# Ten output weight blocks by way of a bf16 copy in DRAM, projection banks emptied first, and the decay tables as a unit of their own

**Profiler page.** How to read it: one execution, slowest core, us unless ns; L and a number is a source line. 1 busy time by engine, 2 the same in 40 slices (tenths; PEclk the granted TensorE clock), 3 DMA queues, 4 the chain that set the end, 5 groups by cost and what they waited for, 6 DMA issues and landing times.

```text
span 1709.7 us, 31962 instructions; the slowest of 8 cores (1682.9 to 1709.7 us)
## 1 busy us (share of the span) xinstructions
PE 1644.7 (96%) x9108; PEld 803.3 (47%) x9108; DVE 1138.4 (67%) x2341; ACT 857.6 (50%) x1979; POOL 866.2 (51%) x1379
## 2 busy tenths in 40 slices
PE   6999889999999999999999999999899999999997
PEld 2444445554454445544544454454445544444443
DVE  2567657777776887787768677767677665444444
ACT  2767656665566666666665665666566620000000
POOL 3265555655565666565655555556566533222221
PEclk9999989999999999999999999999999999999999
DMA  9976783382248224522642373139465876544421
GB/s 150 152 102 118 120 124 86 78 145 63 56 86 131 63 70 98 116 71 63 123 82 64 75 131 71 54 75 141 98 122 113 185 197 199 138 139 136 135 93 74
DMA packets 180218, 185.30 MB, mean 108 GB/s; under 512 B 118668, under 2 KB 136844, under 8 KB 175820
## 3 DMA queue, kind: packets, MB, share of 16 engines
q1 hardware_dynamic: 162620, 120.07, 29.3%
q0 software_dynamic: 17424, 63.18, 23.3%
HBM read 193.50 MB, written 34.60 MB: 133 GB/s over the span
## 4 chain that ended last, share of the span: by engine, by line
PE 84%; DMA 10%; issue 2%; DVE 1%; ACT 1%; POOL 1%; SPq 0%; DVEq 0%; ACTq 0%; another core or an unknown queue 0%; POOLq 0%
PE bank L536 84%; DMA rowb<-arowd 4%; DMA btok<-BT 3%; DMA xq<-xT 3%; DMA slab<-w_out 1%; DMA xtok<-xsf 0%; ACT L547 0%; DVE acc L569 0%; ACT dec L547 0%; POOL xq L597 0%; POOL slab L597 0%; DVE BT L569 0%; DVE xt L569 0%; DVE xsf L569 0%; SPq L595 0%
## 5 line engine op out<-in xcount | busy, mean ns | idle before, releaser
L536 PE MATMUL bank<-xq,slab 128*128 128x512 bf16 x3072 | 731.8, 381 | 5.3 <-DMA slab<-wpack 2.7
L536 PE MATMUL bank<-slab,xq 128*128 128x512 bf16 x2048 | 482.1, 380 | 0.6 <-DMA slab<-wpack 0.6
L536 PEld LDWEIGHTS bank<-xq,slab 128*128 128x128 bf16 x3072 | 293.3, 98 | 312.5 <-issue 15.2
L569 DVE SCALAR_TENSOR_TENSOR acc<-u,cst,acc 128x512 f32<-128x512 f32 x384 | 317.6, 832 | 40.0 <-ACT acc L547 18.5
L536 PEld LDWEIGHTS bank<-slab,xq 128*128 128x128 bf16 x2048 | 198.3, 98 | 215.0 <-issue 3.2
L547 ACT ACTIVATE dec<-rowb,nb 128x128 bf16<-128x128 f32 x512 | 201.8, 397 | 48.5 <-PE bank L536 26.6
L547 ACT ACT_TABLE_LOAD x18 | 23.1, 1283 | 316.5 <-DVE mv L1135 308.7
L547 ACT ACTIVATE P<-bank,boff 128x512 bf16<-128x512 f32 x192 | 131.2, 683 | 78.0 <-PE bank L536 76.8
L536 PE MATMUL bank<-wo,mTa 128*128 128x512 bf16 x704 | 163.4, 379 | 0.0
L558 POOL TENSOR_TENSOR xdd<-xtok,dtde 128x256 bf16<-128x256 bf16 x120 | 82.9, 693 | 128.7 <-PE bank L536 85.9
L569 DVE SCALAR_TENSOR_TENSOR xt<-xt,bank 128x512 f32<-128x512 f32 x64 | 43.8, 685 | 138.5 <-PE bank L536 138.3
(11 more groups left out here) (108 smaller groups left out, 2245.6 us busy)
## 6 DMA issues: line engine op xcount, KB each, us to landing
slab<-wpack POOLq DMA_DIRECT2D x80, 512.0 KB, 7.4
rowb<-arowd SPq DMA_DIRECT2D x128, 256.0 KB, 3.5
xt<-x_tok SPq DMA_DIRECT2D x16, 1024.0 KB, 5.6
out<-xt SPq DMA_DIRECT2D x15, 1024.0 KB, 4.0
xq<-xT POOLq DMA_DIRECT2D x16, 512.0 KB, 26.5
gbc<-growd SPq DMA_DIRECT2D x32, 256.0 KB, 4.1
mixd<-yn SPq DMA_DIRECT2D x128, 64.0 KB, 2.0
slab<-w_out POOLq DMA_DIRECT2D x13, 512.0 KB, 10.4
```

The source lines that it names most:

```text
L536: fns.append(lambda e, o=o, a=a, b=b, s=s, t=t: e.matmul(o, a, b, start=s, stop=t))
L569: return p.op("dve", [lambda e: e.scalar_tensor_tensor(out=o, in0=a, scalar=s, in1=b, op0=op0, op1=op1)], dve_us(n, nptr) + (0.12 if nptr ...
```

**Starting point.**

| what | value |
|---|---|
| time, median of 3 runs | 1702.08 us (1698.3 to 1717.66) |
| profiled execution | 1711.28 us, span 1709.7 us (core 1, the slowest) |
| spans of the eight cores in it | 1689.7, 1709.7, 1683.7, 1692.5, 1683.1, 1696.1, 1692.3, 1682.9 us |
| TensorE busy on core 1 | 1644.7 us, 96% of the span |
| VectorE, ScalarE, GpSimd busy on core 1 | 1138.4, 857.6, 866.2 us |
| TensorE waiting for the transposed B (btok) | 14.5 us on core 1, 4.7 on core 5, none listed on cores 2 and 3 |

**Task.**

```python
proj = x @ w_in                                   # (b, 2048, 10280)
q, k, v, f_logit, z_att, z_ssd, xbc, dt_raw = jnp.split(proj, ...)
log_f = log_sigmoid(f_logit + b_forget)           # F = cumsum(log_f)
att = fox_attention(q, k, v, log_f)               # softmax(q k / sqrt(d) + F[t] - F[s]), causal
att = att * silu(z_att)
xs, Bm, Cm = jnp.split(silu(causal_depthwise_conv(xbc, conv_w, conv_b)), ...)
dt = softplus(dt_raw + dt_bias)
y = ssd_chunked(xs, dt, -exp(a_log), Bm, Cm) + d_skip * xs    # chunks of 128, states carried on
y = gated_group_rmsnorm(y, z_ssd, ssd_norm_w)
h = concatenate([att, y]) @ w_out                 # (2048, 3072) @ (3072, 2048)
out = layer_norm(alpha * x + h, ln_g, ln_b)
```

**Change tried.** Five edits:

1. The model of the scheduler takes the transfers xtok and btok (DMA transposes of x and B), rowb and gbc (broadcast rows) to land 6 or 3 us later than before.
2. The second head group, too, reads the single row copies; the 15 further copies are written in the second group, not in the first.
3. The second half of fdt (transposes and tables of a quarter) becomes a unit "tab", which comes four units later and uses two of the three projection banks in place of the two banks of the attention's output.
4. The evictions of projection banks get priorities about 44 us earlier, ahead of nearly all else on ScalarE and VectorE.
5. The output weight blocks 14 to 23 are cast from fp32 to a bf16 scratch in DRAM (wob) by GpSimd's queue, one in each of the steps 14 to 23; at the turn they are read from there by SyncE's queue, half the bytes and no cast.

```diff
+LATE = {"xtok": 6.0, "btok": 6.0, "rowb": 3.0, "gbc0": 3.0, "gbc1": 3.0}
...
-                o.fin = dma_free[o.eng] + 1.6
+                o.fin = dma_free[o.eng] + 1.6 + LATE.get(o.key[:4], 0.0)
...
+    wob = nc.dram_tensor("wob", [10, 128, D], BF16, kind="Internal").ap()
...
-        return (slice(0, 1), [1, 128, 512], b_row1[q]) if i == 0 else (slice(0, 16), [16, 8, 512], b_row[q])
+        return (slice(0, 1), [1, 128, 512], b_row1[q]) if i < 2 else (slice(0, 16), [16, 8, 512], b_row[q])
...
+    def prologue_tables(q, t):
...
+        B1 = PROJ[pi[0] % 3]
+        B2 = PROJ[(pi[0] + 1) % 3]
+        pi[0] += 2
...
-        p.op("pe", fns, 0.6, [bc, bs, b_idn], [bkb[PV0]], pr, tail=0.2)
-        CPY("dve", tokt[:, :, :].rearrange("p a b -> p (a b)"), banks[PV0][:, :], 512, [bkb[PV0]], [b_tokt], pr)
-        MMS([(banks[PV1][:, 0:256], idn[:, 128:256], tokt[:, :, 0:64], True, True, 256, True)], [b_tokt, b_idn],
-            [bkb[PV1]], pr)
+        p.op("pe", fns, 0.6, [bc, bs, b_idn], [bkb[B1]], pr, tail=0.2)
+        CPY("dve", tokt[:, :, :].rearrange("p a b -> p (a b)"), banks[B1][:, :], 512, [bkb[B1]], [b_tokt], pr)
+        MMS([(banks[B2][:, 0:256], idn[:, 128:256], tokt[:, :, 0:64], True, True, 256, True)], [b_tokt, b_idn],
+            [bkb[B2]], pr)
...
-        ACT(u[:, 3:515], banks[bk][:, :], AF.Copy, 512, [bkb[bk]], [bu], t)
-        ACT(a[:, :], banks[bk][:, :], AF.Identity, 512, [bkb[bk], b_c2], [ba], t, bias=cb2[:, blk:blk + 1],
+        ACT(u[:, 3:515], banks[bk][:, :], AF.Copy, 512, [bkb[bk]], [bu], t + -44)
+        ACT(a[:, :], banks[bk][:, :], AF.Identity, 512, [bkb[bk], b_c2], [ba], t + -44, bias=cb2[:, blk:blk + 1],
...
-            CPY("act", kt[:, :], banks[bk][:, :], 512, [bkb[bk]], [bk_], t + 4)
+            CPY("act", kt[:, :], banks[bk][:, :], 512, [bkb[bk]], [bk_], t + -40)
...
-            STT(GZ[r][0][:, tt, :], tz[:, 128:384], 1.0, banks[bk][:, 256:512], ALU.add, ALU.mult, 256,
-                [btz, bkb[bk]], [GZ[r][1]], t + 4)
+            STT(GZ[r][0][:, tt, :], tz[:, 128:384], 1.0, banks[bk][:, 256:512], ALU.add, ALU.mult, 256,
+                [btz, bkb[bk]], [GZ[r][1]], t + -40)
...
-    first = [("fdt", 0), ("k", 0), ("xs0", 0), ("q", 0), ("xs1", 0), ("k", 1), ("xs0", 1), ("q", 1), ("fdt", 1),
-             ("xs1", 1), ("B", 0), ("B", 1), ("C", 0), ("C", 1)]
+    first = [("fdt", 0), ("k", 0), ("xs0", 0), ("q", 0), ("xs1", 0), ("tab", 0), ("k", 1), ("xs0", 1), ("q", 1),
+             ("fdt", 1), ("xs1", 1), ("B", 0), ("B", 1), ("tab", 1), ("C", 0), ("C", 1)]
...
-                kinds = ["fdt"] + kinds
+                kinds = ["fdt"] + kinds[:4] + ["tab"] + kinds[4:]
...
-        if i == 0:
-            copy_rows(q, T[0] + 40, b_mix_att[0][q])
+        if i == 1:
+            copy_rows(q, T[0] + 40, b_mix_att[1][q])
...
+    b_wob = [Buf("wob%d" % n) for n in range(10)]
+    for n in range(10):
+        DMA("pool", [(wob[n], w_out[14 + n])], "wc%d" % (n % 2), [], [b_wob[n]], start[14 + n] + 8, 1 << 20, 200.0,
+            after=[b_mix_att[(9 + n) // 4][(9 + n) % 4]])
     for kb, (ap, buf, pr) in enumerate(homes):
-        DMA("pool", [(ap[:, :], w_out[kb])], "wo%d" % kb, [], [buf], pr, 1 << 20)
+        if kb < 14:
+            DMA("pool", [(ap[:, :], w_out[kb])], "wo%d" % kb, [], [buf], pr, 1 << 20)
+        else:
+            DMA("sp", [(ap[:, :], wob[kb - 14])], "wo%d" % kb, [b_wob[kb - 14]], [buf], pr, 1 << 19)
```

More of the change, by code:

```diff
@@ L725, in prologue_quarter @@
                     cs[32:64, :].rearrange("p (c l) -> p c l", c=4))], "row%d" % q, [bc], [b_row1[q]], pr, 81920, 30.0)
+    def prologue_tables(q, t):
+        sp_, e_, cs = [x[:, :] for x in tmps]
+        bs, be, bc = b_pt
+        pr = t - 40
+        B1 = PROJ[pi[0] % 3]
+        B2 = PROJ[(pi[0] + 1) % 3]
+        pi[0] += 2
         lst = []
@@ L732, in prologue_quarter @@
         for (c, o, src) in lst:
-            fns.append(lambda e, c=c, o=o, src=src: e.transpose(banks[PV0][:, c * 128 + o:c * 128 + o + 64],
+            fns.append(lambda e, c=c, o=o, src=src: e.transpose(banks[B1][:, c * 128 + o:c * 128 + o + 64],
                                                                 src[:, c * 128:(c + 1) * 128], idn[0:64, 0:64]))
-        p.op("pe", fns, 0.6, [bc, bs, b_idn], [bkb[PV0]], pr, tail=0.2)
-        CPY("dve", tokt[:, :, :].rearrange("p a b -> p (a b)"), banks[PV0][:, :], 512, [bkb[PV0]], [b_tokt], pr)
-        MMS([(banks[PV1][:, 0:256], idn[:, 128:256], tokt[:, :, 0:64], True, True, 256, True)], [b_tokt, b_idn],
-            [bkb[PV1]], pr)
-        ae = banks[PV1][:, 0:256].rearrange("p (c w) -> p c w", w=64)
+        p.op("pe", fns, 0.6, [bc, bs, b_idn], [bkb[B1]], pr, tail=0.2)
+        CPY("dve", tokt[:, :, :].rearrange("p a b -> p (a b)"), banks[B1][:, :], 512, [bkb[B1]], [b_tokt], pr)
+        MMS([(banks[B2][:, 0:256], idn[:, 128:256], tokt[:, :, 0:64], True, True, 256, True)], [b_tokt, b_idn],
+            [bkb[B2]], pr)
+        ae = banks[B2][:, 0:256].rearrange("p (c w) -> p c w", w=64)
         cs_ = slice(4 * q, 4 * q + 4)
@@ L744, in prologue_quarter @@
         CPY("dve", G_tok[:, cs_, :], tokt[:, :, 0:8], 32, [b_tokt], [bt], pr)
-        ACT(cd[:, cs_, :], ae[:, :, 32:64], AF.Exp, 128, [bkb[PV1]], [bt], pr)
+        ACT(cd[:, cs_, :], ae[:, :, 32:64], AF.Exp, 128, [bkb[B2]], [bt], pr)
         if q < 3:
-            CPY("dve", gref[:, q + 1, :], ae[:, 3, 0:8], 8, [bkb[PV1]], [b_tab[q + 1]], pr)
-        TT("dve", tmp2[:, :, :], ae[:, :, 32:64], at_, ALU.subtract, 128, [bkb[PV1], b_tokt], [b_tmp2], pr)
+            CPY("dve", gref[:, q + 1, :], ae[:, 3, 0:8], 8, [bkb[B2]], [b_tab[q + 1]], pr)
+        TT("dve", tmp2[:, :, :], ae[:, :, 32:64], at_, ALU.subtract, 128, [bkb[B2], b_tokt], [b_tmp2], pr)
         ACT(tmp2[:, :, :], tmp2[:, :, :], AF.Exp, 128, [], [b_tmp2], pr)
@@ L813, in do_unit @@
             prologue_quarter(q, t)
+        elif kind == "tab":
+            prologue_tables(q, t)
         elif kind in ("xs0", "xs1", "B", "C"):
@@ L842, in do_unit @@
             qt, bq = QT[r]
-            ACT(qt[:, :], banks[bk][:, :], AF.Copy, 512, [bkb[bk]], [bq], t + 4, scale=SCALE)
+            ACT(qt[:, :], banks[bk][:, :], AF.Copy, 512, [bkb[bk]], [bq], t + -40, scale=SCALE)
         else:
@@ L847, in do_unit @@
             bk = unit_tok(i, q, tt, t)
-            CPY("act", v[:, tt, 0:128], banks[bk][:, 0:128], 128, [bkb[bk]], [bv], t + 4)
+            CPY("act", v[:, tt, 0:128], banks[bk][:, 0:128], 128, [bkb[bk]], [bv], t + -40)
             tz, btz = TZ[tt % 2]
-            ACT(tz[:, :], banks[bk][:, 128:512], AF.Tanh, 384, [bkb[bk]], [btz], t + 4, scale=0.5)
+            ACT(tz[:, :], banks[bk][:, 128:512], AF.Tanh, 384, [bkb[bk]], [btz], t + -40, scale=0.5)
             STT(GZA[r][0][:, tt, :], tz[:, 0:128], 1.0, banks[bk][:, 128:256], ALU.add, ALU.mult, 128,
-                [btz, bkb[bk]], [GZA[r][1]], t + 4)
+                [btz, bkb[bk]], [GZA[r][1]], t + -40)
             STT(GZ[r][0][:, tt, :], tz[:, 128:384], 1.0, banks[bk][:, 256:512], ALU.add, ALU.mult, 256,
-                [btz, bkb[bk]], [GZ[r][1]], t + 4)
+                [btz, bkb[bk]], [GZ[r][1]], t + -40)
     pbi = [0]
@@ L1021, in due @@
         return t
-    first = [("fdt", 0), ("k", 0), ("xs0", 0), ("q", 0), ("xs1", 0), ("k", 1), ("xs0", 1), ("q", 1), ("fdt", 1),
-             ("xs1", 1), ("B", 0), ("B", 1), ("C", 0), ("C", 1)]
+    first = [("fdt", 0), ("k", 0), ("xs0", 0), ("q", 0), ("xs1", 0), ("tab", 0), ("k", 1), ("xs0", 1), ("q", 1),
+             ("fdt", 1), ("xs1", 1), ("B", 0), ("B", 1), ("tab", 1), ("C", 0), ("C", 1)]
     first += [("tok%d" % tt, q) for q in (0, 1) for tt in range(4)]
     for n, (kind, q) in enumerate(first):
-        do_unit(kind, q, 0, q, due())
+        do_unit(kind, q, 0, q, due() if kind != "tab" else T[0])
     for s in range(32):
@@ L1037, in build_program @@
             for kind in kinds:
-                t = due()
+                t = due() if kind != "tab" else T[0]
                 do_unit(kind, s, i, q, t)
```

**After the run.** The kernel now needs 0.84% less time.

| | before | after |
|---|---|---|
| median of ten runs each | 1706.88 us | 1692.63 us |
| ratio, with 95% interval | | 0.9916 [0.9892, 0.994] |
| spans of the eight cores in the profiled execution | 1682.9 to 1709.7 us, mean 1691.2 | 1676.4 to 1688.6 us, mean 1681.6 |
| TensorE waits, mean of the eight cores | 37.9 us | 31.1 us |

The kernel became 0.84% faster, 14.3 us of 1706.9.

The account below looks back on a forecast made before the run. TensorE, busy 96% of the span, was taken to bound the kernel, so only its idle time could be won. Terms of -6, -8, about -1 and +2 us summed to -13 us, 1689 us, range 1677 to 1704.

Parts of the forecast that it names:

- within 1%: Outcome for the whole kernel: time within 1% of before, chance 0.55; faster by over 1% 0.36, slower by over 1% 0.09.
- a term of 8 us: Slowest core, nearly all outside 100 to 240 us: of 14.5 us waiting for transposed B, -8 by giving TensorE other work first.
- a term of 6 us: From 100 to 240 us: free attention banks and quieter queues give back about half of 12 us, -6.
- Emptying projection banks earlier removes no wait of any size.: Early evictions of the projection banks: claimed to remove no wait of any size, with no term in the sum.
- At the turn 1 us: Slowest core's 1.4 us wait for output weights at the turn: halving the bytes gives about -1, 2 or 3 on other cores.
- The casts and the more cautious schedule: Ten casts in mid run, over queues 41% busy, and a schedule that assumes more latency: +2 us.
- The danger named for the other side: Casts and moved copies delay transposes over 6 us, steps 14 to 23 lose 2 us each, early evicting delays exponentials: about 1712 us.

**Why the prediction was right, and by which causes.**

The main cause of the measured gain is a pair of edits to the fixed order of instructions: the scheduler's model takes the transposed and broadcast operands to land 3 or 6 us later, and the evictions of the projection banks go ahead of other work. On the kernel before, the pair alone gave 0.9899 [0.9856, 0.9942], the gain of the whole change (0.9916), while either half alone gave none (1.0027 and 1.0029). The bf16 scratch, which the change is named for, is not the main cause: without it the changed kernel still had 0.9941.

The prediction was 1689 us, 13 us less than before, within a range of 1677 to 1704, and "within 1%" as the likeliest case; 1692.6 us and -0.84% were measured. That the sum came out right is in part luck. It adds up a term for each edit, and the parts do not add up that way: with the evictions back at their old priorities, which the sum held to be worth nothing, the changed kernel was 10 us slower than before, where the sum would leave 13 us of gain; without the longer landing times (a term of 8 us) it was 15 us slower, where the sum would leave 5 of gain; and with the first group as before (a term of 6 us) it was 20 us faster, where the sum would leave 7.

1. Eight us were to come from the waits for the transposed B on the slowest core (14.5 us), because a schedule that expects late transposes gives TensorE other work first. The mechanism is shown: the waits of TensorE for transposes are 3.8 us a core before and 1.0 after (here and below, means of the eight cores of a profiled execution), and in the changed kernel without the longer landing times they are 25.0 and the kernel takes 1723.5 us. They went although the worst transposes of x land later after the change (23.6 to 28.3 us on the eight cores, 7.5 to 12.1 before): the slack covers what got worse. But the longer landing times alone, on the kernel before, gave no gain (1.0027), so the term is worth what it was given only beside the early evictions.

2. "Emptying projection banks earlier removes no wait of any size." This is the step that failed. It was read from the trace of before, in which TensorE hardly waits for banks (0.7 us a core). But that trace shows the waits of the old order; with the longer landing times the order is another, and in it TensorE waits for banks: 16.3 us a core with these landing times alone, 19.9 in the changed kernel with the old priorities. The changed kernel with the old priorities was slower than the kernel before (1.006 [1.0035, 1.0086]).

3. Six us were to come from the first 240 us, by tables in other banks and quieter queues. In the whole change TensorE's busy time from 100 to 240 us rose from 124.9 to 130.3 us on the slowest cores and by 2.4 us in the mean of the eight (128.4 to 130.8). The mechanism is real on the kernel before: with the new first group and the scratch, but without the pair, TensorE was busy for 193.5 of the 200 us from 100 to 300, against 188.0 before, and its waits for P (the exponentials and their masks) fell from 9.7 to 0.7 us. But the pair of order edits alone, with the old first group, had 192.9 us there and no wait for P, so beside it nothing was left to gain: the whole change had 190.7, and with the first group put back as before the kernel was no slower (0.9885 [0.9851, 0.9918] against 0.9916). In the whole change the new first group brought a wait for VectorE to empty a bank of the attention's output (6.4 us a core; 1.3 with the first group as before), and the moved row copies brought later transposes of x.

4. At the turn 1 us was forecast on the slowest core and 2 or 3 on others. The waits for output weights were 3.1 us a core before and none after; with the scratch left out of the change they were 3.7, and the kernel was 4.3 us slower by the difference of the two ratios, whose intervals overlap. The direction and the rough size were right. The Trainium skill, "DMA: Bandwidth & Descriptors", section "SWDGE vs HWDGE vs iDMA", says that a cast during a transfer has to go through GpSimd's queue. This trace agrees as far as it goes: all ten casts into the scratch are issued by GpSimd, and the ten reads at the turn, which no longer cast, by SyncE.

5. The casts and the more cautious schedule were to cost 2 us. In the changed kernel the casts cost next to nothing: with them and without them TensorE was busy in 628.6 and 628.7 of the 630 us from 540 to 1170 (means of the eight cores). The danger named for the other side, casts and moved copies that meet the transposes, was real, and the slack kept it away: beside a cast, transposes of x that took 7.4 to 9.5 us without the casts took 17.4 to 22.9, yet from 460 to 560 us TensorE waited for a transpose only once, 2.1 us on one of the eight cores. The kernel before with the scratch and the new first group, but without the pair, was slower by 25 us (1.0147 [1.0089, 1.0204]), with 22.0 us of waits for transposes a core; the forecast had allowed for 1712 us, 10 more than before, should the delays outgrow the slack.

Some things stay open. That the pair works because slack lets projections run ahead and so fills their three banks sooner is argued from which waits come and go, not shown by a run that varies the number of banks. And each kernel here is a single order drawn by the same list scheduler: that the waits for transposes and for banks move with the edits in both settings, on top of the kernel before and inside the change, speaks against mere luck of the draw, but how much of each per mille is luck was not tried. The effects were not simply additive either: each half of the pair alone cost 0.3% on the kernel before, but took off 0.6 to 0.9% when it was added to the scratch and the first group (1.0147 to 1.0060 and 1.0087). Whether the casts or the moved copies cost more in the kernel without the pair was not run.

**What to carry to other kernels.**

In a kernel whose engines follow a fixed order, the waits in a trace belong to that order: an edit that looks useless because its wait is not in the trace can be what another edit needs, so order edits are tried alone and together. On the kernel before, slack for operands whose landing time scatters paid only together with a quick release of the banks. A sum of one term for each edit can hit the total while single terms fail; leaving out one edit at a time shows that. Traffic that is moved to a quieter place should be checked there by the longest landing times of what it meets, not by the mean share of the queues: the share was 0.49 with the casts and 0.44 without, the longest transposes beside one cast 17.4 to 22.9 us and 7.4 to 9.5.

**What the runs showed of the hardware.**

A long wait of TensorE can cost more than its own length, since the granted clock falls behind it. The timeline of the slowest core before, around the longest wait for the transposed B (start us, us from the first to the last, instruction, count, and in brackets the idle time before):

```profile
1192.10 1.03 PE L536 MATMUL bank<-xq,slab 128*128 128x512 bf16 x4
1192.96 0.39 PE L536 MATMUL bank<-V,P 128*128 128x129 bf16 x4
...
1201.60 0.37 PE L536 MATMUL bank<-xdd,btok 128*128 128x256 bf16 x1 [5.80 <-DMA btok<-BT]
1201.76 1.91 PE L536 MATMUL bank<-xq,slab 128*128 128x512 bf16 x4
...
1203.90 0.64 PE L536 MATMUL bank<-V,P 128*128 128x129 bf16 x4
...
1204.76 1.03 PE L536 MATMUL bank<-xq,slab 128*128 128x512 bf16 x4
```

After 5.80 us of idle time four matmuls of 512 columns take 1.91 us where they had taken 1.03, and three us later they take 1.03 again. In the 20 us from 1190 the mean granted clock was 0.83, between the full level of 2.4 GHz (1.00) and the half level of 1.2 GHz (0.50); the columns are length, TensorE's busy time and count, clock, DMA share, GB/s:

```profile
1190.00:1210.00 20.00, 13.92 (x80) 0.83 1.12 145
```

The Trainium skill, "TensorE: Matmul & The Clock Gate", section "Part 1: The HAM clock gate", says that TensorE's clock is gated by its own recent activity, throttled by default and released by work; this trace agrees, with the 5.80 us of idle time ahead of the slower matmuls. The first four matmuls alone lost 0.88 us to it. After the 8.6 us of idle time in the kernel after, eight such matmuls took 3.62 us, where eight had taken 1.89 just before the wait for B. Over whole runs it adds up: without the longer landing times the changed kernel had 19.2 us more of waits a core than the kernel before, and a mean span 25.1 us longer. How much of the difference of 6 us is the clock was not worked out.

Between 300 and 1300 us a DMA transpose of x or B took 2.4 us to land at the shortest, 2.4 to 4.2 us in the median of a core, and up to 29.5 us at the longest, beside a copy of rows within DRAM that was issued within a microsecond of it (the change without the scratch). Beside a cast of output weights the longest from 500 to 560 us took 17.4 to 22.9 us on the eight cores, and 7.4 to 9.5 without the casts. The mean DMA share from 540 to 1170 us, 0.41 to 0.49 on the slowest cores, says nothing of that.
